# Products of two heads in one kind of quarter instead of two, in the triangular inverse of a hybrid encoder on Trainium2

## The chip, the cores and the metric

The program runs on one core of one Trainium2 chip. Its engines are TensorE (PE, with its weight loads PEld), VectorE (DVE), ScalarE (ACT), GpSimd (POOL) and SyncE (SP), each with a queue of its own; they meet at semaphores. The metric is the device time of one execution in microseconds (us), as the median of several runs. Everything is float32.

## The reference

Two layers of an encoder for a sequence of 256 tokens with 1024 channels. Each layer is a feed-forward part, a mixer and another feed-forward part, each with a norm before and after. The mixer has three branches (RWKV-7, Mamba-2, differential attention) which are gated and summed. The change lies in the RWKV-7 branch, which has 16 heads of 64 channels and runs forward and backward over the tokens:

```
def step(state, inp):
    r_t, w_t, k_t, v_t, a_t, b_t = inp
    sa = jnp.einsum("bhij,bhj->bhi", state, a_t)
    state = (state * w_t[:, :, None, :] + sa[..., None] * b_t[:, :, None, :]
             + v_t[..., None] * k_t[:, :, None, :])
    return state, jnp.einsum("bhij,bhj->bhi", state, r_t)
...
y = y_fwd + y_bwd
```

The recurrence inside a chunk of tokens is solved in closed form: the chunk's products of a and b form a triangular matrix, and what is needed is the inverse of identity minus that matrix.

## The kernel before

**Stages.** Each layer does the first feed-forward part, the projection of the mixer, the loop over pairs of heads, the Mamba-2 branch, the attention, the merge and the second feed-forward part. The weights of the projection stream through a ring of two slots. A part of the projection (16 groups of 512 columns, 32 units of 16 matmuls) isn't done in one stretch: its matmuls fill the places in which TensorE would wait in the loop over pairs. The table FILL_PAIR says how many of them stand at each point of a pair, and `fill(p, point)` issues them; the sum over the table, 54 for a pair, is the same before and after. ScalarE takes finished units out of PSUM banks 1 and 7.

**A pair.** Two heads share the 128 partitions, head 0 in 0 to 63 and head 1 in 64 to 127. A sequence is 4 chunks (CH) of 64 tokens (L), in two directions d. Each product is 64 rows by 64 columns of the array, which is a quarter of it. Two helpers issue a product for both heads. `by_head` reads a head's partitions and writes to the same ones: quarters (0, 0) and (1, 1). `by_other_head` reads one head's partitions and writes to the other's, so that the other two quarters are used, and the result lies exchanged between the heads. Values are kept exchanged too (vtm), so that by_other_head turns them back.

**Order inside a pair.** First the masked products for d = 0 and d = 1 (semaphores m1_done and m2_done), from which VectorE makes the matrices mb and mk, and two copies of the triangular matrix, dd[:, d, 0] and, exchanged, dd[:, d, 1]. ScalarE copies btm and ktm out. Then LV = 5 levels build the inverse, by blocks of 2, 4, 8, 16 and 32. A level is: F (8 matmuls for each direction, f_done), VectorE's mask of it into ee (e_ready), DE (16 matmuls for each direction in levels 0 to 3, 8 in level 4; de_done), and VectorE's add into dd (dd_ready). F of the next level waits for dd_ready of its direction. Between F and DE of levels 0 to 3 stand two fill matmuls (points k0 to k3). After the levels a loop over the 4 chunks carries the state: first products into bank 4 (r_done), VectorE copies them (r_evac), products with the inverse (u_done), VectorE's copy (u_evac), and the state's update (s_done, s_evac), with fill at points r, u and s.

**VectorE beside it.** In pairs 1, 2, 3, 5, 6 and 7 VectorE also does the convolution of the Mamba-2 branch, as "taps" (SCALAR_TENSOR_TENSOR at L1891). `convolve(n)` issues the next n of 96 taps for a layer, 16 in each of these pairs. In the loop over chunks it prepares the decay of the next pair, with a scan at j = 1.

All operations of TensorE here have the line of the helper mm (L965), and VectorE's L1885 (tensor_tensor), L1888 (tensor_scalar) or L1891. An fp32 matmul shows as two records, and so does its weight load.

Of the kernel before, what the change touches and what calls it, by code (L numbers as in the profile page):

```python
# [20 lines left out]
P = 128  # L21
# [40 lines left out]
def silu_order(i):  # L62
# [9 lines left out]
FILL_PAIR = (("ops", 12), ("mid", 8), ("lv", 8), ("k0", 2), ("k1", 2), ("k2", 2), ("k3", 2),  # L72
             ("r0", 1), ("u0", 1), ("s1", 1), ("r1", 1), ("u1", 1), ("s2", 3), ("r2", 1), ("u2", 1), ("s3", 1),
# [43 lines left out]
CONV_AT_LEVELS = CONV_SIGMOID = {1: 0, 2: 1, 3: 2, 5: 3, 6: 4, 7: 5}  # L117

# [46 lines left out]
def build(nc, a, out):  # L165
    with ExitStack() as ctx:
# [796 lines left out]
        def _(pe):  # L963
# [124 lines left out]
            for l in range(DEPTH):  # L1088
# [139 lines left out]
                def pair_body(p, first, last):  # L1228
# [8 lines left out]
                    for d in range(2):  # L1237
# [5 lines left out]
                        for c in range(CH):  # L1243
# [3 lines left out]
                            by_other_head(ps[:, 2 + bank, at:at + 3 * L], kdec[:, d, c, :], moving, to_other=True)  # L1247
                            at = 6 * L + (c % 2) * L
                            ins = by_head(ps[:, bank, at:at + L], ar[:, d, c, 0, :], bdec[:, d, c, :])
                            keys = by_other_head(ps[:, 2 + bank, at:at + L], bdec[:, d, c, :], ar[:, d, c, 0, :], to_other=True)  # L1250
                        ins.then_inc(m1_done.sem, 1)
                        keys.then_inc(m2_done.sem, 1)
                    fill(p, "lv")
                    for k in range(LV):
                        w = p * 2 * LV + 2 * k
                        for d in range(2):
# [6 lines left out]
                            for c in range(CH):  # L1263
                                ins = by_other_head(joined(ps[:, 2 + 2 * d, c * 32:(c + 1) * 32], k), mb[:, d, c, 0:L],
                                                    half_blocks(dd[:, d, 0, c, :], k, d), to_other=True)
# [3 lines left out]
                        for d in range(2):  # L1269
                            pe.wait_ge(*e_ready(l, w + d + 1))  # L1270
                            for c in range(CH):
                                at = P + c * 32
                                if k < LV - 1:
                                    by_other_head(joined(ps[:, 2 + 2 * d, at:at + 32], k), dd[:, d, 1, c, :],
                                                  half_blocks(ee[:, k, d, c, :], k, d), to_other=True)
                                ins = by_head(joined(ps[:, 3 + 2 * d, at:at + 32], k), ee[:, k, d, c, :],
                                              half_blocks(dd[:, d, 1, c, :], k, 1 - d))
                            ins.then_inc(de_done.sem, 1)

# [4 lines left out]
                    for d in range(2):  # L1284
                        c = chunk(d, 0)
                        ins = by_head(ps[:, 4, d * L:(d + 1) * L], mk[:, d, c, 0:L], vtm[:, c, :])
# [6 lines left out]
                    for j in range(CH):  # L1293
                        if j:
                            fill(p, f"s{j}")
                            pe.wait_ge(*s_evac(l, 3 * p + j))
                            for d in range(2):
                                c = chunk(d, j)
                                ins = by_other_head(ps[:, 4, d * L:(d + 1) * L], ar[:, d, c, 0, :], st8[:, j, d, :], False, d == 1,
                                                    to_other=True)  # L1300
# [13 lines left out]
                        if j == 0:  # L1314
# [1245 lines left out]
```

## Time and profile before

| | |
|---|---|
| median of 3 runs | 3026.78 us (3025.62 to 3028.12) |
| profiled execution | 3025.62 us, span 3023.9 us, mean granted clock 0.962 |
| PE busy | 2738.6 us (91%) |
| PEld busy | 1950.1 us (64%) |
| DVE busy | 1460.7 us (48%) |
| ACT busy | 438.5 us (15%) |
| 64x64 matmul records | 15136 (and as many loads) |
| DMA | mean 147 GB/s |

A busy TensorE isn't one at its peak, since matmuls are pipelined and their ends are modelled. Small matmuls in different quarters of the array overlap, so that their busy time and their durations say little of their pace; the distance of the starts does. The share of busy time is a mean over stages.

### The profile page before, as it was taken

The page shows a single profiled execution, that of the slowest core. Times are in us where ns is not written, and L with a number is a line of the kernel's source. Part 1 is how long each engine was busy: PE and PEld are TensorE (multiplying, and loading weights), DVE is VectorE, ACT ScalarE, POOL GpSimd, SP SyncE. Part 2 cuts the span into 40 slices and gives each one's busy share as a digit, 9 for nine tenths or more (in the row PEclk, how much of TensorE's full clock was granted, in tenths as well). Part 3 has the DMA queues.
Part 4 walks back from the last instruction along what each step waited for, and adds up shares of the span by engine and source line. Part 5 has one row for each costly group of instructions (what it writes and reads, how often), then busy time and mean ns, then how long its engine had stood idle before and what let it go on. Part 6 is the DMA issues. An engine that isn't in the chain of part 4 may idle for free.

```text
span 3023.9 us, 52528 instructions
## 1 busy us (share of the span) xinstructions
PE 2738.6 (91%) x23229; PEld 1950.1 (64%) x23229; DVE 1460.7 (48%) x2570; ACT 438.5 (15%) x860; POOL 233.0 (8%) x360
## 2 busy tenths in 40 slices
PE   4999799999998888799979979999999988787998
PEld 3776677777774444377757758777777644444775
DVE  4451246776766856213025422567767578442001
ACT  0000122221212212000000001222212112210000
POOL 7000101100001101010000001020000010100000
PEclk7999899999999999899989999999999999998999
DMA  8784232223226432373549833323222453322442
GB/s 316 272 324 153 91 125 104 99 82 105 75 88 235 135 135 84 112 279 126 167 146 329 297 111 127 132 93 108 77 95 82 150 183 126 127 92 104 153 150 87
DMA packets 226051, 444.22 MB, mean 147 GB/s; under 512 B 7432, under 2 KB 102214, under 8 KB 225824
## 3 DMA queue, kind: packets, MB, share of 16 engines
q1 hardware_dynamic: 211136, 395.59, 37.6%
q0 software_dynamic: 12960, 38.98, 3.9%
q10 hardware_dynamic: 1728, 6.29, 0.5%
q8 instruction: 182, 2.98, 0.4%
q14 instruction: 45, 0.37, 0.0%
HBM read 422.88 MB, written 17.96 MB: 146 GB/s over the span
## 4 chain that ended last, share of the span: by engine, by line
PE 68%; DVE 11%; issue 10%; DMA 6%; ACT 2%; POOL 2%; SPq 1%; DVEq 0%; POOLq 0%; ACTq 0%
PE ps L965 67%; DMA ring<-in_ffn_w 3%; DVE scratch L1885 3%; DVE scratch L1888 2%; DVE scratch L1891 2%; DMA scratch<-fill_scratch 2%; DVE merged L2084 1%; DVE hT L1888 1%; ACT scratch L1582 1%; DVE scratch L2098 1%; DMA scratch<-acs_scratch 1%; DMA ring<-in_w_in 1%; PE ps L997 0%; DVE x L1885 0%; ACT scratch L1859 0%
## 5 line engine op out<-in xcount | busy, mean ns | idle before, releaser
L965 PE MATMUL ps<-hT,ring 128*128 128x256 f32 (+1 forms) x4992 | 1157.3, 387 | 33.5 <-DVE hT L1888 31.0
L965 PEld LDWEIGHTS ps<-hT,ring 128*128 128x128 f32 (+1 forms) x4992 | 938.3, 192 | 195.3 <-DVE hT L1888 33.2
L965 PE MATMUL ps<-scratch 64*64 64x32 f32 (+7 forms) x15136 | 860.4, 255 | 75.8 <-ACT scratch L1832 26.9
L965 PEld LDWEIGHTS ps<-scratch 64*64 64x64 f32 (+4 forms) x15136 | 569.2, 140 | 398.7 <-issue 228.0
L1885 DVE TENSOR_TENSOR scratch<-scratch,ps 128x256 f32<-128x256 f32 (+3 forms) x304 | 153.4, 505 | 795.5 <-ACT scratch L1592 672.9
L965 PE MATMUL ps<-ring,hT 128*128 128x256 f32 (+1 forms) x1280 | 429.6, 483 | 7.0 <-DVE hT L2526 4.9
L965 PEld LDWEIGHTS ps<-ring,hT 128*128 128x128 f32 x1280 | 239.7, 195 | 156.2 <-issue 127.0
L1885 DVE TENSOR_TENSOR scratch<-scratch 128x512 f32<-128x512 f32 (+5 forms) x450 | 296.5, 659 | 70.6 <-DMA scratch<-acs_scratch 24.4
L965 PE MATMUL ps<-ring,scratch 128*128 128x512 f32 x512 | 237.1, 602 | 2.9 <-DVE scratch L1888 2.3
L1891 DVE SCALAR_TENSOR_TENSOR scratch<-scratch,ccol 128x1024 f32<-128x1024 f32 x126 | 164.2, 1303 | 4.5
L1592 ACT ACTIVATE scratch<-ps 128x512 f32<-128x512 f32 x44 | 26.3, 597 | 950.9 <-PE ps L965 950.9
L965 PEld LDWEIGHTS ps<-ring,scratch 128*128 128x128 f32 x512 | 94.9, 195 | 97.2 <-issue 91.5
L1891 DVE SCALAR_TENSOR_TENSOR scratch<-ps,der,scratch 128x255 f32<-128x255 f32 (+1 forms) x112 | 54.0, 482 | 150.6 <-ACTq L1619 147.2
L1888 DVE TENSOR_SCALAR scratch<-scratch 128x64 f32<-128x64 f32 (+6 forms) x256 | 89.2, 348 | 36.8 <-ACTq L1861 14.2
L1885 DVE TENSOR_TENSOR scratch<-ps,lvl 128x128 f32<-128x128 f32 (+1 forms) x224 | 73.7, 329 | 65.8 <-PE ps L965 63.4
L763 POOL TENSOR_TENSOR stat<-stat,mhalf 128x2 f32<-128x2 f32 x12 | 8.5, 706 | 1152.9 <-DVE stat L1888 1152.9
L997 PE MATMUL ps<-ident,scratch 128*128 128x128 f32 x96 | 21.6, 418 | 82.8 <-DVE scratch L1888 82.8
L997 PEld LDWEIGHTS ps<-ident,scratch 128*128 128x128 f32 x96 | 19.4, 224 | 87.0 <-DVE scratch L1888 76.6
L1825 ACT ACTIVATE scratch<-scratch 128x1024 f32<-128x1024 f32 x32 | 33.8, 1055 | 151.2 <-DVE scratch L1888 151.2
L1617 ACT ACTIVATE scratch<-ps,der 128x256 f32<-128x256 f32 (+1 forms) x56 | 26.5, 473 | 196.2 <-PE ps L965 194.8
L852 POOL TENSOR_TENSOR scratch<-scratch 128x1024 f32<-128x1024 f32 x8 | 19.3, 2409 | 367.8 <-ACT scratch L1652 367.8
L1885 DVE TENSOR_TENSOR scratch<-ps,rmask 128x512 f32<-128x512 f32 x64 | 44.2, 691 | 2.2
(217 smaller groups left out, 1390.5 us busy)
## 6 DMA issues: line engine op xcount, KB each, us to landing
ring<-in_w_in SPq DMA_DIRECT2D x56, 2048.0 KB, 8.8
ring<-in_ffn_w SPq DMA_DIRECT2D x88, 1024.0 KB, 10.0
scratch<-in_ada_w SPq DMA_DIRECT2D x36, 2048.0 KB, 14.4
scratch<-in_ffn_w SPq DMA_DIRECT2D x44, 1024.0 KB, 5.1
scratch<-acs_scratch POOLq DMA_DIRECT2D x32, 512.0 KB, 5.1
ring<-in_w_branch_mamba SPq DMA_DIRECT2D x8, 2048.0 KB, 8.0
scratch<-fill_scratch SPq DMA_DIRECT2D x4, 2048.0 KB, 14.3
ring<-in_w_branch_rwkv SPq DMA_DIRECT2D x4, 2048.0 KB, 11.5
```

Of the source, the lines that this page charges most:

```text
L852: pool.tensor_tensor(v, v, zsig, ALU.mult).then_inc(silu_product.sem, 1)
L965: return pe.matmul(o, lhsT, rhs, start=start, stop=stop)
L997: ins = pe.transpose(o, xn[:, t, kt * P:(kt + 1) * P], ident[:, :])
L1582: own.step(act.activation(yt[:, :], src[t], ACT.Square, accum_out=stat[:, t:t + 1]))
L1592: act.activation(sgm[:, j % 2, :], ps[:, 2 * (g % 2), :], ACT.Sigmoid).then_inc(ffn_sig.sem, 1)
L1617: own.step(act.activation(dst, ps[0:cols, 2 * pair + m // 2, (m % 2) * S:(m % 2 + 1) * S], ACT.Identity, scale=der[0:cols, ds(mcol, 1)]))
L1825: act.activation(wx[:, n, :, :], wx[:, n, :, :], ACT.Exp).then_inc(seg_exp.sem, 1)
L1885: return dve.tensor_tensor(o, i0, i1, op)
L1888: return dve.tensor_scalar(o, i0, s1, s2, op0, op1)
L1891: return dve.scalar_tensor_tensor(out=o, in0=i0, scalar=s, in1=i1, op0=op0, op1=op1)
L2084: own.step(dve.reciprocal(kk_sq_buf, kk_sq_buf))
L2098: own.step(dve.tensor_tensor_scan(gi.rearrange(f512), reset[:, :, :].rearrange("p a b -> p (a b)"), lwb.rearrange(f512), 0.0, ALU.mult, AL ...
```

## The change

Each of these is in the diff below.

- The product F moves from by_other_head to by_head, and into bank 2 + d.
- The first product of DE moves from by_other_head to by_head, and both results of DE lie in bank 4 + d.
- The exchanged product of the masked stage (b times a, by_other_head) goes; VectorE makes dd[:, d, 1] from the same PSUM values as mb. m2_done is raised by the last product with kdec.
- First products and values move to by_other_head (values_share); the products with st8 and the product with the inverse move to by_head.
- The wait for the last dd_ready moves from the loop over chunks (j = 0) to before the first products. Two fill matmuls stand before it (k4), and point s2 has one instead of three.
- VectorE's taps: 2 after the mask and 2 after the add of levels 0 to 3; before, 2 after the mask, 2 ahead of pair_finish, 4 and 2 in the masked stage.

```diff
-FILL_PAIR = (("ops", 12), ("mid", 8), ("lv", 8), ("k0", 2), ("k1", 2), ("k2", 2), ("k3", 2),
-             ("r0", 1), ("u0", 1), ("s1", 1), ("r1", 1), ("u1", 1), ("s2", 3), ("r2", 1), ("u2", 1), ("s3", 1),
+FILL_PAIR = (("ops", 12), ("mid", 8), ("lv", 8), ("k0", 2), ("k1", 2), ("k2", 2), ("k3", 2), ("k4", 2),
+             ("r0", 1), ("u0", 1), ("s1", 1), ("r1", 1), ("u1", 1), ("s2", 1), ("r2", 1), ("u2", 1), ("s3", 1),
...
+CONV_RUN = 2
...
                             by_head(ps[:, bank, at:at + 3 * L], bdec[:, d, c, :], moving)
-                            by_other_head(ps[:, 2 + bank, at:at + 3 * L], kdec[:, d, c, :], moving, to_other=True)
+                            keys = by_other_head(ps[:, 2 + bank, at:at + 3 * L], kdec[:, d, c, :], moving, to_other=True)
+                            if c == CH - 1:
+                                keys.then_inc(m2_done.sem, 1)
                             at = 6 * L + (c % 2) * L
                             ins = by_head(ps[:, bank, at:at + L], ar[:, d, c, 0, :], bdec[:, d, c, :])
-                            keys = by_other_head(ps[:, 2 + bank, at:at + L], bdec[:, d, c, :], ar[:, d, c, 0, :], to_other=True)
                         ins.then_inc(m1_done.sem, 1)
-                        keys.then_inc(m2_done.sem, 1)
...
-                                ins = by_other_head(joined(ps[:, 2 + 2 * d, c * 32:(c + 1) * 32], k), mb[:, d, c, 0:L],
-                                                    half_blocks(dd[:, d, 0, c, :], k, d), to_other=True)
+                                ins = by_head(joined(ps[:, 2 + d, c * 32:(c + 1) * 32], k), mb[:, d, c, 0:L],
+                                              half_blocks(dd[:, d, 0, c, :], k, d))
...
-                                at = P + c * 32
                                 if k < LV - 1:
-                                    by_other_head(joined(ps[:, 2 + 2 * d, at:at + 32], k), dd[:, d, 1, c, :],
-                                                  half_blocks(ee[:, k, d, c, :], k, d), to_other=True)
-                                ins = by_head(joined(ps[:, 3 + 2 * d, at:at + 32], k), ee[:, k, d, c, :],
+                                    by_head(joined(ps[:, 4 + d, c * 32:(c + 1) * 32], k), dd[:, d, 1, c, :],
+                                            half_blocks(ee[:, k, d, c, :], k, d))
+                                ins = by_head(joined(ps[:, 4 + d, P + c * 32:P + (c + 1) * 32], k), ee[:, k, d, c, :],
                                               half_blocks(dd[:, d, 1, c, :], k, 1 - d))
                             ins.then_inc(de_done.sem, 1)
+                    fill(p, "k4")
+                    pe.wait_ge(*dd_ready(l, (p + 1) * 2 * LV))
...
-                        ins = by_head(ps[:, 4, d * L:(d + 1) * L], mk[:, d, c, 0:L], vtm[:, c, :])
+                        ins = values_share(ps[:, 4, d * L:(d + 1) * L], mk[:, d, c, 0:L], c, True, True)
...
-                                ins = by_other_head(ps[:, 4, d * L:(d + 1) * L], ar[:, d, c, 0, :], st8[:, j, d, :], False, d == 1,
-                                                    to_other=True)
+                                ins = by_head(ps[:, 4, d * L:(d + 1) * L], ar[:, d, c, 0, :], st8[:, j, d, :], False, d == 1)
...
-                        if j == 0:
-                            pe.wait_ge(*dd_ready(l, (p + 1) * 2 * LV))
...
-                            ins = by_other_head(ps[:, 5, d * L:(d + 1) * L], dd[:, d, 1, chunk(d, j), :], rs[:, d, :])
+                            ins = by_head(ps[:, 5, d * L:(d + 1) * L], dd[:, d, 1, chunk(d, j), :], rs[:, d, :])
...
-                        if p in CONV_AT_LEVELS:
-                            convolve(2)
                         pair_finish(p - 1)
...
+                        own.step(tt(quarters(dd[:, d, 1]), weights[:, :, :, 0:L], masked(lvl[:, 1 - d, 0, :]).to_broadcast(b44), ALU.mult))
                         raised(tt(quarters(mb[:, d]), weights[:, :, :, 0:2 * L], rm, ALU.mult), m1_evac(l, u + 1))
-                        dve.wait_ge(*ktm_evac(l, u + 1))
-                        exchanged = ps[:, 4:6, 6 * L:8 * L].rearrange("p b (c w) -> p b c w", c=2)
-                        own.step(tt(quarters(dd[:, d, 1]), exchanged, masked(lvl[:, 1 - d, 0, :]).to_broadcast(b44), ALU.mult))
...
+                        dve.wait_ge(*ktm_evac(l, u + 1))
...
-                        if p in CONV_AT_LEVELS:
-                            convolve(2 if d else 4)
...
-                            found = ps[:, 2 + 2 * d, 0:P].rearrange("p (c b i) -> p c b i", c=CH, i=h)
+                            found = ps[:, 2 + d, 0:P].rearrange("p (c b i) -> p c b i", c=CH, i=h)
...
-                            convolve(2)
+                            convolve(CONV_RUN)
...
-                            gain = ps[:, 2 + 2 * d + u0:4 + 2 * d, P:2 * P].rearrange("p u (n i) -> p u n i", i=2 << k)
+                            gain = ps[:, 4 + d, u0 * P:2 * P].rearrange("p (u n i) -> p u n i", u=2 - u0, i=2 << k)
                             raised(tt(both, both, gain, ALU.add), dd_ready(l, w + d + 1))
+                        if k < LV - 1 and p in CONV_AT_LEVELS:
+                            convolve(CONV_RUN)
```

TensorE at the end of the levels of pair 0, before. The names in brackets are the semaphores waited for; ring and hT are fill, 64x32 the last F and DE, 64x64 the first products and the values.

```order
L965 MATMUL ps<-scratch 64x32 [waits e_ready]
L965 MATMUL ps<-scratch 64x32 x7
L965 MATMUL ps<-scratch 64x32 [waits e_ready]
L965 MATMUL ps<-scratch 64x32 x7
L965 MATMUL ps<-scratch 64x64 x24
L965 MATMUL ps<-ring,hT 128x256
L965 MATMUL ps<-scratch 64x64 [waits r_evac,dd_ready]
```

The same place after the change.

```order
L966 MATMUL ps<-scratch 64x32 [waits e_ready]
L966 MATMUL ps<-scratch 64x32 x7
L966 MATMUL ps<-ring,hT 128x256 x2
L966 MATMUL ps<-scratch 64x64 [waits dd_ready]
L966 MATMUL ps<-scratch 64x64 x23
L966 MATMUL ps<-ring,hT 128x256
L966 MATMUL ps<-scratch 64x64 [waits r_evac]
```

The wait for dd_ready stands ahead of the 24 products, with two fill matmuls ahead of it.

VectorE in the last levels of pair 1, before: the masks (ps, lvl), the taps (L1891), the adds (scratch, ps).

```order
L1885 TENSOR_TENSOR scratch<-ps,lvl 128x8x16 x2
L1891 SCALAR_TENSOR_TENSOR scratch<-scratch,prm 128x254 x2
L1885 TENSOR_TENSOR scratch<-scratch,ps 128x2x8x16 x2
L1885 TENSOR_TENSOR scratch<-ps,lvl 128x4x32 x2
L1885 TENSOR_TENSOR scratch<-scratch,ps 128x4x32 x2
```

The same place after the change.

```order
L1886 TENSOR_TENSOR scratch<-ps,lvl 128x8x16 x2
L1892 SCALAR_TENSOR_TENSOR scratch<-scratch,prm 128x255 x2
L1886 TENSOR_TENSOR scratch<-scratch,ps 128x2x8x16 x2
L1892 SCALAR_TENSOR_TENSOR scratch<-scratch,prm 128x254 x2
L1886 TENSOR_TENSOR scratch<-ps,lvl 128x4x32 x2
L1886 TENSOR_TENSOR scratch<-scratch,ps 128x4x32 x2
```

Two taps now stand between the adds of one level and the masks of the next.

## Rows read from the trace of the kernel before

**Rows 1.** The line of the core: span, mean granted clock.
```profile
core 0: 3023.9 us, clock 0.962
```
**Rows 2.** The page's first part: busy us, share of the span, instructions.
```profile
PE 2738.6 (91%) x23229; PEld 1950.1 (64%) x23229; DVE 1460.7 (48%) x2570; ACT 438.5 (15%) x860; POOL 233.0 (8%) x360
```
**Rows 3.** Stretches of one pair: pairs 3 and 4, and pair 6 of layer 1.
```profile
core 0: us, PE busy (x) PEld busy (x) DVE busy (x) ACT busy (x) POOL busy (x), PEclk, DMA share, GB/s
646.50:699.30 52.80, 51.82 (x964) 41.16 (x958) 39.04 (x90) 12.53 (x24) 3.72 (x6) 1.00 0.31 106
699.30:752.10 52.80, 51.83 (x966) 41.16 (x958) 31.84 (x76) 8.75 (x19) 3.17 (x5) 1.00 0.24 77
2295.50:2348.30 52.80, 51.83 (x965) 41.16 (x958) 39.99 (x92) 12.04 (x23) 1.63 (x2) 1.00 0.28 99
```
**Rows 4.** Timeline of pair 3, levels 0 and 1: start, us, instruction, idle before.
```profile
655.92 1.01 PEld L965 LDWEIGHTS ps<-scratch 64*64 64x64 f32 x32 [0.33 <-issue]
656.69 0.29 DVE L1885 TENSOR_TENSOR scratch<-ps,lvl 128x128 f32<-128x128 f32 x1
656.97 0.73 PEld L965 LDWEIGHTS ps<-hT,ring 128*128 128x128 f32 x4
...
657.49 1.00 DVE L1891 SCALAR_TENSOR_TENSOR scratch<-prow,prm,scratch 128x254 f32<-128x254 f32 x2
658.03 1.03 PEld L965 LDWEIGHTS ps<-scratch 64*64 64x64 f32 x64 [0.33 <-issue]
...
658.84 0.89 DVE L1885 TENSOR_TENSOR scratch<-scratch,ps 128x256 f32<-128x256 f32 x2 [0.35 <-PE ps L965]
659.31 1.01 PEld L965 LDWEIGHTS ps<-scratch 64*64 64x64 f32 x32 [0.26 <-DVE scratch L1885]
...
660.37 0.73 PEld L965 LDWEIGHTS ps<-hT,ring 128*128 128x128 f32 x4
```
**Rows 5.** Timeline of pair 3, last levels and values.
```profile
668.22 1.02 PEld L965 LDWEIGHTS ps<-scratch 64*64 64x64 f32 x64 [0.33 <-issue]
...
669.50 3.33 PEld L965 LDWEIGHTS ps<-scratch 64*64 64x64 f32 x112 [0.26 <-DVE scratch L1885]
...
670.27 0.29 DVE L1885 TENSOR_TENSOR scratch<-ps,lvl 128x128 f32<-128x128 f32 x1 [0.36 <-PE ps L965]
...
671.86 0.29 DVE L1885 TENSOR_TENSOR scratch<-scratch,ps 128x128 f32<-128x128 f32 x1 [0.18 <-PE ps L965]
...
672.89 0.30 PEld L965 LDWEIGHTS ps<-hT,ring 128*128 128x128 f32 x2
```
**Rows 6.** Timeline of pair 3, masked products of d = 1 and taps.
```profile
650.17 2.05 DVE L1891 SCALAR_TENSOR_TENSOR scratch<-scratch,prm 128x255 f32<-128x255 f32 x4
650.34 1.86 PEld L965 LDWEIGHTS ps<-scratch 64*64 64x64 f32 x64 [0.33 <-issue]
```
**Rows 7.** Timeline of pair 3 around the fill point s2.
```profile
679.50 1.23 DVE L2098 TENSOR_TENSOR_SCAN scratch<-reset,scratch 128x512 f32<-128x512 f32 x1
679.73 1.16 PEld L965 LDWEIGHTS ps<-hT,ring 128*128 128x128 f32 x6
...
681.68 0.54 PEld L965 LDWEIGHTS ps<-scratch 64*64 64x64 f32 x24 [0.79 <-DVE scratch L1888]
```
**Rows 8.** Two stalls (pairs 1 and 5), and stretches around the second.
```profile
554.84 0.90 PEld L965 LDWEIGHTS ps<-scratch 64*64 64x64 f32 x43 [1.31 <-issue]
777.78 2.69 PEld L965 LDWEIGHTS ps<-scratch 64*64 64x64 f32 x69 [1.22 <-issue]
770.00:778.70 8.70, 7.30 (x246) 6.11 (x247) 4.87 (x13) 3.82 (x5) 0.00 (x0) 1.00 0.70 243
778.70:782.10 3.40, 3.40 (x59) 2.63 (x54) 1.27 (x3) 0.00 (x0) 0.00 (x0) 0.50 0.02 5
```
**Rows 9.** The 64x32 products of the whole span, shapes kept apart.
```profile
L965 PE MATMUL ps<-scratch 64*64 64x32 f32 x7168 | 182.3, 221 | 14.8 <-issue 5.3 <-DVE scratch L1885 0.6
```

More of the change, by code:

```diff
@@ L1319, in pair_body @@
                                 c = chunk(d, j + 1)
-                                by_head(ps[:, 4, d * L:(d + 1) * L], mk[:, d, c, 0:L], vtm[:, c, :], d == 0, False)
-                            ins = by_other_head(ps[:, 5, d * L:(d + 1) * L], dd[:, d, 1, chunk(d, j), :], rs[:, d, :])
+                                values_share(ps[:, 4, d * L:(d + 1) * L], mk[:, d, c, 0:L], c, d == 0, False)
+                            ins = by_head(ps[:, 5, d * L:(d + 1) * L], dd[:, d, 1, chunk(d, j), :], rs[:, d, :])
                             if d == 0 and j < CH - 1:
                                 c = chunk(d, j + 1)
-                                by_head(ps[:, 4, d * L:(d + 1) * L], mk[:, d, c, 0:L], vtm[:, c, :], d == 0, False)
+                                values_share(ps[:, 4, d * L:(d + 1) * L], mk[:, d, c, 0:L], c, d == 0, False)
                         ins.then_inc(u_done.sem, 1)
```

## The prediction

> **What bounds the kernel now.** First the line of the core and the busy times: one core, a span of 3023.9 us [rows 1], TensorE busy in 91% of it and VectorE in 48% [rows 2]. The diff touches only the loop over pairs of heads, so I next split the span into stretches. One pair takes 52.80 us, and TensorE is busy for 51.82 us of it; the next pair, without convolution taps, and one of the second layer take the same 52.80 us although VectorE's work differs (39.04, 31.84 and 39.99 us) [rows 3]. So a pair is a chain paced by TensorE, and VectorE sets it only where TensorE waits. Sixteen such pairs (8 in each of 2 layers) are some 850 us of the span.
>
> Then the timeline of weight loads inside one pair, since every matmul here has its load, and fp32 shows two records for each product. Three kinds of stretch alternate in each level [rows 4]: F (32 loads, products of one kind, both directions) takes 1.01 us; fill (4 loads of the projection) leads to the next start 1.06 us later; DE (64 loads, of two kinds) takes 1.03 us. The reader should see that **twice the loads take the same time in DE**. F uses only the cross-head function: two of the four 64x64 quarters of the array. DE issues the cross-head function and the same-head function in turn: all four quarters. Pace per load: 1.01 us less one load's own 0.13 over 31 is 28 ns in F, 14 ns in DE. That the kind of product alone doesn't decide it is seen in the last level: DE there is same-head only (32 loads), and F, DE and 48 further loads of the values, 112 in all, take 3.33 us [rows 5], near 29 ns each, though nothing is wider than 64 columns.
>
> **The change part by part.** The times are those of the profiled execution (3025.62 us; its span 3023.9 us, so 1.7 us lie around it), which is 1.2 us under the median of 3026.78 us.
>
> *Levels.* DE of levels 0 to 3 now uses the same-head function for both products. 64 loads all fall on two quarters, at F's pace of 29 ns: 1.86 us from first to next in place of 0.93. Follow one level, with DE's start as 0. Before: VectorE's first add starts at 0.81 (658.84 against 658.03), which is 0.35 after the half of DE it needs has been issued (0.46), and the next F starts at 1.28 [rows 4]. After: the first direction is issued at 0.93, its add starts at 1.28 and ends at 1.70 (0.42 each, from 0.89 for two), under DE's second half. That half ends at 1.86, and F's first half follows at once, to 2.32. The second add starts at 1.86 + 0.35 = 2.21 and ends at 2.63, so F's second half waits until 2.66 and ends at 3.12. Fill starts 0.13 later (3.25) and the next DE at 4.31. Before, from fill to fill, this is 660.37 - 656.97 = 3.40 [rows 4]. So a level costs +0.92 us, four per pair: **+3.68 us per pair**.
>
> *The taps.* Twelve pairs (six of each layer) carry 16 taps. Before, 8 stand in the levels, 2 before the pair's norm is finished and 6 after the masks; now 16 stand in the levels, half of them after the adds. A pair of taps takes 1.00 us [rows 4]. After the second add it runs from 2.63 to 3.63, and the mask of F, which could start at 1.86 + 0.78 = 2.64 (0.78 is 656.69 less 655.92, the same distance in the first level), starts at 3.63 and ends at 3.92; the second one ends at 4.24. In levels 0 to 3 fill covers that, as DE isn't due before 4.31. Before the last level there is no fill: DE starts at 3.97, and its second half at 4.43 in place of 3.79 in a pair without taps. **+0.64 us in 12 pairs.** What the taps leave behind gives nothing back: four of them run from 650.17 to 652.22 while TensorE does its masked products from 650.34 on [rows 6], and a pair without any is as long [rows 3].
>
> *The end of the levels.* The gain now lies in the bank that the value products write, so the wait for the last add moves ahead of these 48 loads, and two fill products (4 loads) stand before it. Before, the value products followed DE directly and hid both adds. The new fill costs 0.13 + 1.06 = about 1.1 us after the last DE (the wait itself, 0.35 + 0.29 after DE, is hidden by it). Then first products and value products are all cross-head: before, 8 same-head loads ran beside the 40 others, now 48 use the same two quarters, +0.23 us at 29 ns. **+1.34 us in 16 pairs.**
>
> *The two fill products taken from s2.* There TensorE waits 0.79 us for VectorE after its six fill loads, behind the 1.23 us scan [rows 7]. Two products less only lengthen that wait: I take 0. Bounds: 0 and -0.86 per pair (4 loads at 0.215).
>
> *Removed and swapped.* 16 matmuls less per pair (256 in all). They used the two cross-head quarters, while the 192 and 64 columns of the same-head products keep the others busy as before. Masked products are 64 loads in 1.86 us [rows 6]; paced by count they would save 0.47 us each, twice a pair (-15 us in all); paced by the fuller quarters, 0. I take 0, near what F and DE show. VectorE does the same five operations in another order; TensorE's next wait comes after fill. In the later products of a pair the kinds are swapped (same-head for cross-head and the reverse) with as many of each: 0, bounded by one load pair, 0.06 us, in three places per pair (0 to +3 us).
>
> *Stalls and the clock.* Waits of TensorE put down to issue stand in few pairs, 1.31 and 1.22 us in the two shown, inside DE and just before F's end, where loads go fastest [rows 8]. Seven of the 64 level spans (four in each pair) hold one, up to some 1 us each. With DE at half the pace about half may go: -3 us (0 to -7). Against it stands the granted clock: it was 0.50 in one stretch behind such a stall (778.70 to 782.10) and 1.00 ahead of it [rows 8]; 69 loads took 2.69 us there, against about 2.0 at full speed, and the pair grew by some 1.5 us after the stall. The change makes a wait of its own before the last DE in pairs with taps (3.12 to 3.97 above). I take four more such falls, +6 us; bounds 0 and one in each of the 12 pairs, +18 us.
>
> Sum: 16 x (3.68 + 1.34) + 12 x 0.64 = 80.3 + 7.7 = 88.0 us; less 3, plus 6: +91 us. 3025.6 + 91 = 3116.6, and on the median 3118 us, 3.0% longer.
>
> **The rivals.**
> *The quarters don't matter* (0.07). If DE kept its pace, levels would stay at 3.40 us, the last DE would still be late by 0.64 us in 12 pairs, and the end of the levels would cost 1.1 us: 16 x 1.1 + 7.7 = 25, 3052 us. For it: the records' ends are modelled. Against it: 64 loads in 1.03 us beside 32 in 1.01 [rows 4]. By the rule of the Trainium skill ("TensorE: Matmul & The Clock Gate", Part 3, The mechanism) a load runs beside a matmul only where their row groups differ, and the two kinds of product of one head share rows; by that rule four quarters load no faster than two and this case's 3052 us would come. The trace disagrees, 16 ns against 32 per load.
>
> *Clock falls everywhere* (0.12). DE is thinner and fill rarer in each level. If the clock fell twice in each pair, at 1.5 us each, that is 48 us in place of 6: 3160 us. For it: [rows 8]. Against: F, as thin, holds 1.00 in all other pairs.
>
> *The other side: faster* (0.03). Mechanism: VectorE's taps after the masks hold back the next TensorE work. It would decide if the 6 taps ended later than fill; each pair of taps is 1.00 us, so up to 3.0 us in 12 pairs, -36 us, which outweighs the rest only if DE also keeps its pace: 3052 - 36 = 3016 us. Against: 52.80 us with and without taps [rows 3].
>
> *It is as forecast* (0.78), whose own range is 3100 to 3135.
>
> **How the numbers follow.** About 0.2% (6 us) can be told from no change. The forecast, the first and the second rival are all slower: 0.96, with a little of each left for an overlap I misjudged; faster 0.03, same 0.01. The range takes in the bounds: 88 less 13 (s2) or 7 (stalls) or part of the 15 (masked products) gives +68; 88 + 18 + 3 gives +109, and part of the clock rival lies above. 3095 to 3142.
>
> **What would show it.** The timeline of a pair after: 64 loads of DE in about 1.9 us; fill to fill 4.3 us; a pair 57.8 us without taps and 58.5 with. A new wait of about 0.8 us for VectorE before the last DE in pairs with taps only; four fill loads between the last DE and the values; the wait at s2 grown from 0.79 to about 1.65 us. The rest of the span unchanged. DE still in 1.03 us, or a pair under 55 us, would make it wrong; so would more than ten falls of the clock in the pairs of heads. The count of 64x32 records stays 7168 [rows 9], so no time comes from fewer of them.

## The result, and the profile after the change

The changed kernel takes 3108.97 us (median of 4 runs, 3108.02 to 3109.89), the kernel before 3027.45 us beside it. These four lie low: over all 20 executions on record (3108.02 to 3125.80 us) the changed kernel's median is 3113.6 us, and the ratio of 1.0289, with a 95% interval of 1.0267 to 1.0311, rests on the 20. One more execution, in a slow state at a mean granted clock of 0.914, took 3205.05 us and is left out. So the kernel is slower by 2.9%, where 3118 us and 3.0% were forecast. The profiled execution took 3115.65 us; its span is 90.0 us longer than that of before [rows 1]. Two lines of the changed kernel's page and trace answer to [rows 1] and [rows 2]: the core with its mean granted clock, and busy us, share of the span and instructions of each engine.

```profile
core 0: 3113.9 us, clock 0.966
```

```profile
PE 2816.3 (90%) x22717; PEld 2015.2 (65%) x22717; DVE 1461.7 (47%) x2570; ACT 438.4 (14%) x860; POOL 233.0 (7%) x360
```

There are 512 records less on PE (256 matmuls), and yet PE is busy for 77.7 us more. VectorE's busy time is the same. Stretches of pair 3 (with taps) and pair 4 (without), the columns as in [rows 3]:

```profile
663.60:722.30 58.70, 56.23 (x930) 44.92 (x924) 40.04 (x92) 12.51 (x24) 3.72 (x6) 1.00 0.28 95
722.30:780.20 57.90, 56.15 (x928) 44.85 (x924) 30.81 (x74) 8.81 (x19) 3.18 (x5) 1.00 0.22 69
```

Both took 52.80 us before. So a pair grew by 5.9 us with taps and by 5.1 without, both at full clock (58.5 and 57.8 us were forecast, 58.7 and 57.9 came), and sixteen such pairs are nearly all of the 90 us.

The timeline of pair 3 shows where: start, us, engine, instruction, idle time before it. The first rows are level 0 and the start of level 1, to be laid beside [rows 4].

```profile
673.00 1.01 PEld L966 LDWEIGHTS ps<-scratch 64*64 64x64 f32 x32 [0.33 <-issue]
...
674.05 0.73 PEld L966 LDWEIGHTS ps<-hT,ring 128*128 128x128 f32 x4
...
675.11 2.41 PEld L966 LDWEIGHTS ps<-scratch 64*64 64x64 f32 x80 [0.33 <-issue]
...
676.35 0.42 DVE L1886 TENSOR_TENSOR scratch<-scratch,ps 128x256 f32<-128x256 f32 x1 [0.78 <-PE ps L966]
677.28 0.42 DVE L1886 TENSOR_TENSOR scratch<-scratch,ps 128x256 f32<-128x256 f32 x1 [0.51 <-PE ps L966]
677.74 1.00 DVE L1892 SCALAR_TENSOR_TENSOR scratch<-scratch,prm 128x255 f32<-128x255 f32 x2
677.76 0.55 PEld L966 LDWEIGHTS ps<-scratch 64*64 64x64 f32 x16 [0.24 <-DVE scratch L1886]
678.35 0.73 PEld L966 LDWEIGHTS ps<-hT,ring 128*128 128x128 f32 x4
...
682.64 0.73 PEld L966 LDWEIGHTS ps<-hT,ring 128*128 128x128 f32 x4
```

F, 32 loads of what is now the same-head kind, still takes 1.01 us. The row of 80 loads holds DE's 64 and the first half of the next F: 2.41 us for 80, that is 0.13 and 79 steps of 29 ns. DE's 64 went in 1.03 us before, at 14 ns. VectorE's two adds, which ran back to back [rows 4], now stand 0.93 us apart (676.35 and 677.28), and the second half of F waits 0.24 us for the second add. From fill to fill it is 682.64 - 678.35 = 4.29 us, where it was 3.40.

The end of the levels in the same pair, beside [rows 5]:

```profile
690.63 1.00 DVE L1892 SCALAR_TENSOR_TENSOR scratch<-prow,prm,scratch 128x254 f32<-128x254 f32 x2
690.65 0.55 PEld L966 LDWEIGHTS ps<-scratch 64*64 64x64 f32 x16 [0.24 <-DVE scratch L1886]
691.67 0.62 DVE L1886 TENSOR_TENSOR scratch<-ps,lvl 128x128 f32<-128x128 f32 x2
...
692.01 1.01 PEld L966 LDWEIGHTS ps<-scratch 64*64 64x64 f32 x32 [0.82 <-DVE scratch L1886]
...
693.06 0.73 PEld L966 LDWEIGHTS ps<-hT,ring 128*128 128x128 f32 x4
...
694.12 1.48 PEld L966 LDWEIGHTS ps<-scratch 64*64 64x64 f32 x48 [0.33 <-issue]
...
695.67 0.30 PEld L966 LDWEIGHTS ps<-hT,ring 128*128 128x128 f32 x2
```

Two taps (690.63) hold back the last masks, and the last DE waits 0.82 us for them. Then come the four loads of the new fill, and the 48 loads of first products and values at 29 ns each.

Two rows of the loop over chunks. The first is the wait behind point s2, 0.79 us in [rows 7] and 1.65 now. The second is a place of which the prediction said 0 to 0.06 us: 16 loads at the fourth chunk (j = 3). They are the two products with st8, the one into bank 4 and the output's into bank 6. Before, the first was cross-head and the second same-head; now both follow one another in the same two quarters.

```profile
704.45 0.54 PEld L966 LDWEIGHTS ps<-scratch 64*64 64x64 f32 x24 [1.65 <-DVE scratch L1889]
...
709.21 0.55 PEld L966 LDWEIGHTS ps<-scratch 64*64 64x64 f32 x16 [0.33 <-issue]
```

Set out by stage, before and after, in us; each number is the distance between the starts of the same products in a pair without stalls. The last F and the last DE count from their fourth product, and a chunk counts from its product with the inverse:

| stage of a pair | before | after | sixteen pairs |
|---|---|---|---|
| four levels, F to F | 13.57 | 16.86 (3.98, then 4.29 to 4.30) | +52.6 |
| last F to last DE, no taps | 1.58 | 1.90 | +5.1 |
| last DE to first products | 0.26 | 1.44 | +18.9 |
| first products to chunk 0 | 1.97 | 2.17 | +3.2 |
| chunk 2 to chunk 3 | 4.55 | 4.76 | +3.4 |
| last F to last DE, with taps (12 pairs) | | 2.61 | +8.5 |
| chunk 1 to chunk 2, last pair of a layer (2) | 4.37 | 3.75 | -1.2 |

That is 90.5 us. Stalls put down to issue, with the stretches of lower clock behind them, cost the pairs 10.2 us before, and 0.9 us now. Against that the changed kernel has five stretches at a granted clock of 0.50 inside pairs, all in pairs with taps; they make these pairs 10.3 us longer in all. The sum is 90.5 - 9.3 + 10.3 = 91.5 us, against the 90.0 of the spans; 1.5 us stays unplaced.

### The profile page after: what moved, and what is told of

It reads as the page before. It is cut to its first block, busy times and chain, and to the rows that moved or that the text cites. A ratio compares the mean times of both kernels' runs of the same rounds, so it can differ in the third digit from the quotient of the medians.

```text
span 3113.9 us, 51488 instructions
## 1 busy us (share of the span) xinstructions
PE 2816.3 (90%) x22717; PEld 2015.2 (65%) x22717; DVE 1461.7 (47%) x2570; ACT 438.4 (14%) x860; POOL 233.0 (7%) x360
## 4 chain that ended last, share of the span: by engine, by line
PE 69%; DVE 11%; issue 10%; DMA 5%; ACT 2%; POOL 2%; SPq 0%; DVEq 0%; POOLq 0%; ACTq 0%
PE ps L966 68%; DVE scratch L1886 3%; DMA ring<-in_ffn_w 3%; DVE scratch L1889 2%; DVE scratch L1892 2%; DMA scratch<-fill_scratch 1%; DVE merged L2085 1%; DVE hT L1889 1%; ACT scratch L1583 1%; DVE scratch L2099 1%; DMA scratch<-acs_scratch 1%; DMA ring<-in_w_in 1%; PE ps L998 0%; DVE x L1886 0%; ACT scratch L1860 0%
## 5 line engine op out<-in xcount | busy, mean ns | idle before, releaser
L966 PE MATMUL ps<-scratch 64*64 64x32 f32 (+6 forms) x14624 | 932.0, 257 | 89.0 <-ACT scratch L1833 26.4
L966 PEld LDWEIGHTS ps<-scratch 64*64 64x64 f32 (+2 forms) x14624 | 635.8, 141 | 422.1 <-issue 216.0
L2221 DVE COPY scratch<-ps 128x128 f32<-128x128 f32 x64 | 18.7, 292 | 66.2 <-PE ps L966 66.2
## 6 DMA issues: line engine op xcount, KB each, us to landing
scratch<-in_ada_w SPq DMA_DIRECT2D x36, 2048.0 KB, 14.4
```

The source lines that it names most:

```text
L966: return pe.matmul(o, lhsT, rhs, start=start, stop=stop)
```

## The experiments

Each of them starts from the kernel before or from the changed one. Kernels timed on one chip share the runs of the kernel before: 3028.4 us for a_cross, g_same, b_taps and c_nok4, 3029.7 for d_taps, e_nokeys, i_state and f_fill, and 3030.8 for h_end and j_k4.

### Quarters: DE's first product alone, taken back and done alone

a_cross is the changed kernel with that product in the other two quarters again, and with F and both results of DE in the banks of before:

```diff
-by_head(joined(ps[:, 4 + d, c * 32:(c + 1) * 32], k), dd[:, d, 1, c, :], ...)
+by_other_head(joined(ps[:, 2 + 2 * d, P + c * 32:P + (c + 1) * 32], k), dd[:, d, 1, c, :], ..., to_other=True)
```

> The changed kernel, but DE's first product goes crosswise again (by_other_head), in the banks that the kernel before used; what it yields for dd[:, d, 0] is therefore exchanged between the heads. All else is as after the change: taps, fill points, masked products, values. Theory (the pace of DE is set by how many quarters of the array its products use): DE's 64 loads take 1.03 us again, pairs without taps lose the 3.28 us that their levels had gained and keep 1.70 + 0.21 for the end of the levels and j = 3; pairs with taps are bound by VectorE, some 0.15 us in a level and 0.7 before the last DE. 16 x 1.9 + 12 x 1.2 = 45 us above the kernel before: 3065 to 3078 us. Rival (the added time comes from the taps or from both results lying in one bank): only the bank changes, so 3109 us stays, or falls by less than 10 us.

g_same is the kernel before with nothing but that product moved the other way:

```diff
-by_other_head(joined(ps[:, 2 + 2 * d, at:at + 32], k), dd[:, d, 1, c, :], ..., to_other=True)
+by_head(joined(ps[:, 2 + 2 * d, at:at + 32], k), dd[:, d, 1, c, :], ...)
```

> The kernel before, but DE's first product is issued by by_head (same-head quarters) into the same bank and columns; dd[:, d, 0] is then not the reference's. Nothing else changes. Theory of the quarters: DE's 64 loads take 1.9 us, a level 4.3 us in place of 3.39, F to F in the first level 3.98, the last DE 0.32 us later because F's second half waits for the add: 3.28 + 0.32 = 3.6 us in 16 pairs, 58 us, less up to 8 us of issue stalls that no longer stand in DE: 3077 to 3086 us. Rival (count of products and of banks set the pace): nothing changes in either, 3027 us.

Both took 3073.46 us, which is chance, since they keep different parts of the change: a_cross 1.0146 of before (1.0129 to 1.0163), inside its range, g_same 1.0147 (1.0123 to 1.0171). The weight loads of pair 3 in a_cross, then in g_same, from the timelines:

```profile
663.70 1.02 PEld L966 LDWEIGHTS ps<-scratch 64*64 64x64 f32 x64 [0.33 <-issue]
664.98 1.01 PEld L966 LDWEIGHTS ps<-scratch 64*64 64x64 f32 x32 [0.26 <-DVE scratch L1886]
666.03 0.73 PEld L966 LDWEIGHTS ps<-hT,ring 128*128 128x128 f32 x4
...
672.27 1.01 PEld L966 LDWEIGHTS ps<-scratch 64*64 64x64 f32 x32 [0.50 <-DVE scratch L1886]
673.32 0.73 PEld L966 LDWEIGHTS ps<-hT,ring 128*128 128x128 f32 x4
```

```profile
668.13 0.73 PEld L965 LDWEIGHTS ps<-hT,ring 128*128 128x128 f32 x4
669.19 2.26 PEld L965 LDWEIGHTS ps<-scratch 64*64 64x64 f32 x80 [0.33 <-issue]
671.84 0.54 PEld L965 LDWEIGHTS ps<-scratch 64*64 64x64 f32 x16 [0.39 <-DVE scratch L1885]
672.43 0.73 PEld L965 LDWEIGHTS ps<-hT,ring 128*128 128x128 f32 x4
```

With the same products, 64 loads go in 1.02 us where the two products use four quarters, and 80 go in 2.26 us where they use two. In g_same nothing else differs from before, and its levels are 4.30 us from fill to fill (672.43 - 668.13), those of the changed kernel to 0.01 us. That settles the main term of the sum. By the rule of the Trainium skill ("TensorE: Matmul & The Clock Gate", Part 3, The mechanism) a load runs beside a matmul only where their row groups differ, by which both kernels should load at one pace; the pair of runs disagrees, 1.02 us for 64 loads against 2.26 for 80.

g_same came out 3.5 us under its range. Its pairs without taps are 56.4 us, +3.6 as the theory wants, 57.6 us in all; less the 10 us of stalls and lower clock in the pairs of before, which are almost gone in it, that is 3076 us, and its runs spread from 3068 to 3083.

a_cross keeps the changed kernel's late taps, and its levels with taps are 3.64 us (673.32 - 669.68 and the like), not 3.40: F's wait is 0.50 us. VectorE sets them; d_taps below shows it alone.

### Taps: taken back, and moved alone

b_taps is the changed kernel with the taps where they stood before, ahead of pair_finish and after the masks, and none after the adds:

```diff
+                        if p in CONV_AT_LEVELS:
+                            convolve(2)
...
+                        if p in CONV_AT_LEVELS:
+                            convolve(2 if d else 4)
...
-                        if k < LV - 1 and p in CONV_AT_LEVELS:
-                            convolve(CONV_RUN)
```

> The changed kernel with the taps where they stood before the change (2 ahead of pair_finish, 4 and 2 in the masked stage, 2 in each level). Theory: the last F's masks come 0.71 us earlier in 12 pairs, 8.5 us, and the falls of the clock in pairs with taps, which follow that wait, go: the profiled execution held 10 us of them, the timed ones hardly any. Median 3098 to 3102 us, profile without falls of the clock inside pairs. Rival (fill hides the taps in the last level too, and the clock falls from the thinner levels): 3109 us, falls as before.

It took 3094.56 us (1.0213, 1.0198 to 1.0229), 14.4 us less than the changed kernel's median of 4 and 19.0 less than that of its 20. The weight loads at the end of the levels of pair 3:

```profile
684.54 1.66 PEld L966 LDWEIGHTS ps<-scratch 64*64 64x64 f32 x48 [0.24 <-DVE scratch L1886]
686.25 0.73 PEld L966 LDWEIGHTS ps<-hT,ring 128*128 128x128 f32 x4
```

and, the stretch of that pair:

```profile
657.50:715.50 58.00, 56.24 (x930) 44.93 (x924) 39.10 (x90) 12.52 (x24) 3.72 (x6) 1.00 0.28 96
```

The last F's second half and the last DE run through in one row of 48 loads, the wait of 0.82 us is gone, and all pairs of the loop are 57.9 to 58.0 us. It gained 3 to 7 us more than expected: no stretch at 0.50 is left inside a pair. The wait for the taps thus costs twice: 8.5 us itself and, by the clock that falls at it, 6 us (on the median of 4) to 10.5 us (on that of 20; 10.3 in the profile).

d_taps puts 2 taps after the mask and 2 after the add into the kernel before, and takes the others away from their places (the reverse of the diff above).

> The kernel before with the taps where the change puts them (2 after the masks and 2 after the adds of levels 0 to 3). Theory: with DE fast, VectorE becomes the bound of a level in pairs with taps: two masks 0.62, two taps 1.00, two adds 0.93, two taps 1.00 make 3.55 us against 3.39, and the last masks are 0.65 us late: 1.1 to 1.3 us in 12 pairs, 13 to 16 us: 3037 to 3044 us. Rival (the taps are hidden by fill wherever they stand): 3027 us.

It took 3059.64 us (1.0106, 1.0084 to 1.0129), some 15 us over the upper end of what was expected. The timeline of pair 3, a level with taps:

```profile
665.76 1.00 DVE L1891 SCALAR_TENSOR_TENSOR scratch<-scratch,prm 128x255 f32<-128x255 f32 x2
666.80 0.88 DVE L1885 TENSOR_TENSOR scratch<-scratch,ps 128x256 f32<-128x256 f32 x2
667.28 1.01 PEld L965 LDWEIGHTS ps<-scratch 64*64 64x64 f32 x32 [0.51 <-DVE scratch L1885]
667.71 1.00 DVE L1891 SCALAR_TENSOR_TENSOR scratch<-scratch,prm 128x254 f32<-128x254 f32 x2
```

VectorE has no gap left: taps 1.00, adds 0.88, taps 1.00, masks 0.62, with 0.02 to 0.04 between them, 3.64 us a level. In the kernel before, TensorE needs 3.40. So in the fast levels VectorE is the bound by 0.25 us, three times a pair, and the last DE is late by 0.70: 12 x 1.45 = 17 us. The other 12 us are not split further; they fit stalls and stretches of lower clock, of which ten begin inside pairs, where the trace of before has two. In the changed kernel a level lasts 4.29 us and hides all four taps. The slow DE is the cover of the late taps. The expectation had the 17 us nearly right (13 to 16) and nothing for the clock.

### The end of the levels: the fill alone, and the fill taken away

j_k4 is the kernel before with the fill and the wait of the changed kernel, all kinds of product as before:

```diff
-             ... ("k3", 2), ("r0", 1), ... ("s2", 3), ...
+             ... ("k3", 2), ("k4", 2), ("r0", 1), ... ("s2", 1), ...
+                    fill(p, "k4")
+                    pe.wait_ge(*dd_ready(l, (p + 1) * 2 * LV))
...
-                        if j == 0:
-                            pe.wait_ge(*dd_ready(l, (p + 1) * 2 * LV))
```

> The kernel before with one edit: two of the three fill products of point s2 stand after the last level, with the wait for the last add behind them and ahead of the first products. All kinds of product are those of before. Theory: the fill leads to the next start 1.06 us later and nothing else gains, 1.1 to 1.2 us from the last DE to the values on top of 0.26, and 1.97 us from there to the fill as before; +18 us, 3042 to 3048 us. Rival (the products of the state loop that no longer wait take it back, since both adds are hidden either way): under 3035 us. Rival (the fill keeps the clock up and saves more falls than it costs): at or under 3030 us, with fewer stretches at a granted clock of 0.50 in the pairs.

h_end is a_cross with the taps taken back too, so that DE and the taps are those of before, and the rest of the change stays; it writes DE's first product to the same places as a_cross.

> The changed kernel with DE's first product of the other-head kind again (in the banks of before) and the taps where they stood before; what is left of the change is the end of the levels, the products removed, F and the later products of the other kind. Theory (quarters for the levels, fill and one kind of value products for the end, 0.21 us at the fourth chunk, nothing for the products removed): levels at 3.40 us with and without taps, 1.44 us from the last DE to the values in place of 0.26, a pair 54.3 us in all sixteen; 16 x 1.5 less 1.2 us at the last pairs, +23 us, 3047 to 3055 us. Rival (the removed products give time back at the masked stage): under 3042 us. Rival (F of the same kind costs something in the levels): over 3060 us and levels over 3.45 us.

j_k4 took 3044.12 us (1.0048, 1.0031 to 1.0065), h_end 3052.03 us (1.0069, 1.0050 to 1.0088), both inside what the theory expected. The weight loads of j_k4 behind the last level of pair 3:

```profile
672.15 0.73 PEld L965 LDWEIGHTS ps<-hT,ring 128*128 128x128 f32 x4
673.21 1.27 PEld L965 LDWEIGHTS ps<-scratch 64*64 64x64 f32 x48 [0.33 <-issue]
674.55 0.30 PEld L965 LDWEIGHTS ps<-hT,ring 128*128 128x128 f32 x2
```

and, the stretch of that pair:

```profile
647.00:700.90 53.90, 52.06 (x960) 41.02 (x956) 38.99 (x90) 12.53 (x24) 3.72 (x6) 1.00 0.30 104
```

The same for pair 3 of h_end:

```profile
676.74 1.48 PEld L966 LDWEIGHTS ps<-scratch 64*64 64x64 f32 x48 [0.33 <-issue]
678.29 0.30 PEld L966 LDWEIGHTS ps<-hT,ring 128*128 128x128 f32 x2
```

and, the stretch of that pair:

```profile
650.60:704.90 54.30, 52.46 (x928) 41.16 (x924) 39.00 (x90) 12.54 (x24) 3.72 (x6) 1.00 0.30 103
```

The fill makes a pair 53.9 us for 52.8, +1.18 between last DE and first products. The four loads take 0.73 us, but 1.06 pass until the next start, since 0.33 stand before the first 64x64 load. The moved wait isn't felt here: those 0.33 us stand behind every fill, and are put down to issue and not to VectorE. "TensorEngine Tiling (Array Packing)" in the Trainium skill (Key Properties) says that a change of tiling mode drains TensorE; each row behind a fill agrees, with at least 0.33. In the other direction the loads show next to nothing: in pair 3 of the changed kernel the last DE's end at 693.02 and the fill's start at 693.06. Then 48 loads take 1.27 us when 8 of them use the other quarters, and 1.48 when none does: 0.21 us, for the 0.23 of the prediction. With the 0.21 at the fourth chunk that is the whole difference of h_end's pair, 54.3 us. So F of the same-head kind, the removed masked products and the other swaps cost and gain nothing that a pair shows.

c_nok4 is the changed kernel with the fill back at s2:

```diff
-             ... ("k3", 2), ("k4", 2), ... ("s2", 1), ...
+             ... ("k3", 2), ("k4", 0), ... ("s2", 3), ...
```

> The changed kernel without fill before the value products (k4 0, s2 3). Theory: TensorE then waits for the last add (0.36 + 0.29 + 0.06 = 0.7 us after the last DE) in place of 1.2 us of fill: -0.5 us in 16 pairs; at s2 the two products stand in a wait of VectorE, and cost 0 in 14 pairs and 0.6 us in the last pair of each layer: -8 + 1.2 = -7 us, 3100 to 3104 us. The wait before the last F's masks and this one then lie close together, so that the clock may fall more often in pairs with taps. Rival (the moved wait costs, not the fill): the same or slower, 3109 us or more.

The expectation failed, and by its sign: 3124.23 us (1.0321, 1.0298 to 1.0344). That is 15 us over the changed kernel's median of 4, and 10.6 over that of its 20; the intervals of the two ratios overlap a little. In pairs without taps the theory holds: the first products start 0.91 us after the last DE in place of 1.44 (the wait for both adds is now bare), and a pair takes 57.4 us for 57.9. In every pair with taps the clock falls. In pair 3, the wait for the taps and behind it the values:

```profile
690.97 1.78 PEld L966 LDWEIGHTS ps<-scratch 64*64 64x64 f32 x32 [0.82 <-DVE scratch L1886]
...
693.35 2.64 PEld L966 LDWEIGHTS ps<-scratch 64*64 64x64 f32 x48 [0.60 <-DVE scratch L1886]
```

The stretches ahead of that wait and behind it (the granted clock is the third number from the right):

```profile
683.00:690.70 7.70, 7.00 (x192) 6.25 (x188) 5.91 (x15) 0.08 (x1) 0.00 (x0) 1.00 0.02 4
690.70:697.60 6.90, 6.17 (x94) 5.27 (x98) 2.06 (x6) 2.61 (x3) 0.00 (x0) 0.51 0.00 0
```

At the granted 1.2 GHz (0.50) the 32 loads of DE take 1.78 us for 1.01, and the 48 of the values 2.64 for 1.48. Such a stretch stands in all 12 pairs with taps, in 5 of the 12 in the changed kernel, and in none with the taps where they were. The same two stretches around the wait of 0.82 us, in pair 2 of the changed kernel:

```profile
620.00:630.10 10.10, 9.37 (x230) 8.07 (x226) 8.12 (x19) 0.00 (x0) 0.00 (x0) 1.00 0.24 74
630.10:636.90 6.80, 6.44 (x84) 5.55 (x84) 2.14 (x6) 2.69 (x3) 0.00 (x0) 0.50 0.74 282
```

So the fill between the last DE and the values costs 0.5 us where the clock stays up. That it holds the clock up where a wait stands ahead of it is not shown. The fill would start 1.05 us after the last DE does (693.06 - 692.01 in the changed kernel), and in 8 of the 12 pairs the low stretch of c_nok4 begins earlier than that. In 4 of these it begins before DE does (at 690.7 in pair 3, with DE at 690.97), as it does in 2 of the 5 pairs of the changed kernel (630.1 above, with DE at 630.46). What comes later cannot have set those off. In the remaining 4 the missing fill or the second wait of 0.60 us may have had a part. Why 12 pairs fell and not 5 stays open.

### Edits priced at nothing

e_nokeys is the kernel before without the exchanged masked products (b times a); VectorE reads other PSUM values in their place.

```diff
-                            keys = by_other_head(ps[:, 2 + bank, at:at + L], bdec[:, d, c, :], ar[:, d, c, 0, :], to_other=True)
```

> The kernel before without the exchanged masked product (16 matmuls of a pair); VectorE masks the kdec products in its place, so dd[:, d, 1] is not the reference's. Theory (the fuller quarters set the masked stage): nothing, 3025 to 3028 us. Rival (TensorE is paced by the count of loads): 0.47 us less in each of 32 masked stages, 3012 us.

It took 3034.54 us (1.0018, 1.0005 to 1.0032), 6.5 us above the range of the theory, and not the 3012 of the rival. The masked products of pair 3:

```profile
650.83 1.84 PEld L965 LDWEIGHTS ps<-scratch 64*64 64x64 f32 x48 [0.33 <-issue]
652.75 3.32 PEld L965 LDWEIGHTS ps<-hT,ring 128*128 128x128 f32 x16
```

48 loads in 1.84 us where 64 took 1.86 [rows 6]: the fuller two quarters set this stage. A quarter of its matmuls can go, or be added, for 0.02 us. The small plus isn't in any stage: a pair without stalls takes 52.75 us, as before. This trace has other stalls and stretches of lower clock than that of before.

i_state changes in the kernel before the kind of the product with st8 alone.

```diff
-                                ins = by_other_head(ps[:, 4, d * L:(d + 1) * L], ar[:, d, c, 0, :], st8[:, j, d, :], False, d == 1, to_other=True)
+                                ins = by_head(ps[:, 4, d * L:(d + 1) * L], ar[:, d, c, 0, :], st8[:, j, d, :], False, d == 1)
```

> The kernel before with the products of the state (ar with st8, into bank 4) in same-head quarters; what is added to the first products is then in the wrong head's rows. Theory: at j = 3 there are no value products beside them, so these 8 loads and the 8 of the output product follow each other in the same two quarters: the group of 16 loads takes 0.55 us in place of 0.34, 0.21 us in 16 pairs, +3.4 us: 3030 to 3032 us. At j = 1 and 2 nothing. Rival (the 0.21 us after the change comes from elsewhere, the fill's order or the product with the inverse): 3027 us and 0.34.

The time, 3032.91 us (1.0005, 0.9993 to 1.0018), cannot tell 3 us from nothing. The trace can. The 16 loads of the fourth chunk of pair 3, in the kernel before:

```profile
686.43 0.34 PEld L965 LDWEIGHTS ps<-scratch 64*64 64x64 f32 x16 [0.33 <-issue]
```

and in i_state:

```profile
688.12 0.54 PEld L965 LDWEIGHTS ps<-scratch 64*64 64x64 f32 x16 [0.33 <-issue]
```

That is 0.20 us more, chunk 2 to chunk 3 takes 4.76 us in place of 4.55, and the chunks ahead of it are unchanged. There the products of the state's update with the values, which are cross-head, stand in the same run of 24 loads: 16 of the 24 fall on one pair of quarters either way, and they take 0.54 us in both kernels.

### An attempt at a gain

f_fill moves one fill product in the kernel before from the end of the masked stage to s2, where TensorE waits 0.79 us [rows 7].

```diff
-             ... ("lv", 8), ... ("s2", 3), ...
+             ... ("lv", 7), ... ("s2", 4), ...
```

> The kernel before with one fill product moved from the point lv to s2 (lv 7, s2 4), where TensorE waits 0.79 us for VectorE. Theory: the wait at s2 takes one more product (0.43 us) whole, and the first F can start 0.43 us earlier, since its second half needs VectorE's masks only 0.36 us before it starts now: -0.4 us in 14 pairs (in the last pair of a layer s2 hides nothing), 3021 us. Rival (lv hides a wait for VectorE or ScalarE): 3027 us or more.

The weight loads around s2 in pair 3:

```profile
680.04 1.59 PEld L965 LDWEIGHTS ps<-hT,ring 128*128 128x128 f32 x8
681.98 0.54 PEld L965 LDWEIGHTS ps<-scratch 64*64 64x64 f32 x24 [0.35 <-DVE scratch L1888]
```

and, the stretch of that pair:

```profile
647.30:699.60 52.30, 51.72 (x964) 41.08 (x958) 38.99 (x90) 12.52 (x24) 3.72 (x6) 1.00 0.31 107
```

The wait shrank to 0.35 us and the pair from 52.8 to 52.3 or 52.4, as it should. Yet the median is 3027.07 us (0.9994, 0.9979 to 1.0008), not the 3021 expected: no change that can be measured. Its runs spread from 3019.9 to 3033.8, and 7 us in sixteen pairs is no more than what stalls and clock do from one execution to the next. No version was found that beats the kernel before by more than that.

## Why the prediction was nearly right, point by point

- **Levels.** Forecast +3.68 us a pair; the levels up to the last DE came to +3.61 (16.86 - 13.57 is 3.29, and 0.32 to the last DE). Fill to fill 4.31 forecast, 4.29 measured. g_same shows the cause alone. Right.
- **End of the levels.** +1.34 forecast, +1.38 measured (1.18 for the fill, 0.20 for the kinds); j_k4 and h_end show the two apart. Right.
- **Taps.** +0.64 us forecast in 12 pairs, +0.71 measured (2.61 - 1.90), and the wait ahead of the last DE 0.82 us. The place and cause are right, the term a tenth small. That the taps' old places give nothing back held: b_taps with them back has the same 58.0 us in pairs with and without taps.
- **Swapped kinds.** Here a step failed. The prediction counted kinds ("as many of each") and set 0 to 0.06 us in three places. What decides is which products stand in one run with no wait between: at the fourth chunk the two products with st8 stood side by side in different kinds and became alike, +0.21 us in each pair, 3.4 us in all (i_state).
- **Fill taken from s2.** 0 was taken, and holds in 14 pairs, whose wait grew from 0.79 to 1.65 us. The last pair of each layer has no scan there, so the two products less are gained, 0.62 us each. The row the term rested on was of a pair that prepares the next one; the last one does not.
- **Removed products.** 0 forecast, 0.02 us in e_nokeys. Right.
- **Stalls.** -3 us taken, about -9 measured. "Half may go" was too careful: g_same, whose only edit is DE's first product, lost nearly all of them too. The reason given, that they stand where loads go fastest, was in part misread. The 1.22 us of [rows 8] have 69 loads behind them, 21 of the last DE and the 48 after it, so this stall stands inside the last DE, at 29 ns a load, and not just before F's end.
- **Clock.** Four falls of 1.5 us, +6 us, forecast; the profiled execution has five in the pairs, 10.3 us, three of 1.5 us and two of 2.9. They stand where forecast, at the wait for the taps: two begin within it, three 1.6 to 1.8 us behind its end. That the two mis-sized terms nearly cancel (+3 forecast together, +1 measured) is luck.

Against the profiled execution, on whose counterpart the sum was set, it missed by 1 us (3116.6 forecast, 3115.65 came). Against the median of four it missed by 9 us, and about half of that is the draw of the four runs, since the median of all 20 is 3113.6 us. The four don't show fewer falls of the clock: their mean granted clocks are 0.963 to 0.968, that of the profiled execution 0.966. The first rival (the quarters don't matter, 3052 us) fell with the 2.41 us of DE; the second (the clock falls everywhere) fell with five falls in sixteen pairs, though c_nok4, with one such stretch in each of 12 pairs, shows how near it was.

## What to carry to other kernels

Count small products by the quarter of the array they use, within each run of products that no wait cuts: the fuller pair of quarters sets the time, and the other pair is free (e_nokeys removed a quarter of a stage for 0.02 us, g_same moved a third of a level's products and lost 0.9 us). Work that is free beside a slow stage has a price as soon as that stage is made faster, so a placement of fill or taps is to be tried with the stage as it will be. A wait that is short by itself is to be priced with the clock that falls at it: b_taps gained more than the wait.

## What was not expected of the hardware

- Stalls put down to issue, of 0.2 to 1.3 us, stand in the levels of the kernel before: three inside a DE that loads at 14 ns, two in the F behind one, and one, of 1.22 us, in the last DE, which loads at 29 ns [rows 8]. With all of DE at 29 ns they are nearly absent (10.2 us in the pairs of before with what follows, 0.9 in the changed kernel), but g_same still has one of 0.80 us in a last DE. What the engine waits for, no view shows; this stays open.
- A wait of 0.82 us can be enough for the clock to fall at it: a stretch at 0.50 stands there in 5 of 12 pairs of the changed kernel, in 12 of 12 in c_nok4, and in none of b_taps, which lacks the wait. What makes the 12 of the 5 isn't shown.
- Behind a fill the next 64x64 load starts at least 0.33 us late in every row shown here, so that two products of fill cost 1.06 us for 0.73 of loads even where nothing else is waited for.
